# Five weight blocks of one projection group: low halves by an adding DMA instead of a VectorE subtraction

## The chip, the cores and the metric

The kernel runs on one core of a Trainium2 chip. The metric is the device time of one execution in microseconds (us). TensorE (PE) does the matrix products, VectorE (DVE), ScalarE (ACT) and GpSimd (POOL) work element by element, and SyncE (SP) issues the loads. Each engine runs its own list of instructions in order, and semaphores tie the lists together.

## The reference

One layer of an encoder on 256 tokens of width 4096, in float32. Cut to what matters here:

```python
h = rms_norm(x, norm_g)
u = h @ w_in                      # (256 x 4096) @ (4096 x 10240)
q, k, v, z = split(u, ...)        # k: 1024 columns, v: 1024 columns
o = windowed_attention(rms_norm(q), rms_norm(k), v, ...)
x = x + (o * silu(z)) @ w_out
x = x + (p @ w_proj) * sigmoid(rms_norm(x, ple_norm_g) @ w_gate)
```

The weights w_in, w_out and w_gate are read once each; the products with them are most of the work. The change lies in the product that gives the first 512 columns of v.

## The kernel before

**Products in two halves.** A float32 number a is split into a high half (a rounded to the matmul type float32r) and a low half (a minus its high half, rounded again). A product is then three matmuls: activations high by weights low, high by high, low by high. So each weight block must be there twice, as `w_hi` and as `w_lo`, before TensorE can use it.

**Blocks, ring and groups.** A weight block is 256 rows by 512 columns of a weight matrix, 512 KB, held as 128 partitions by 1024 numbers. A group g of 512 output columns takes 16 blocks (HALVES), numbered i = 0 to 15. The buffers `raw`, `w_hi` and `w_lo` have four slots each (RING), and block i uses slot i % 4. Groups 0 and 1 make the keys (in another tiling), group 2 (the first value group, which the change touches) and group 3 make v, group 4 the first queries, and later groups queries and gates by turns.

**The way of a block.**

- SP loads it into `raw` (`load`, line 391) once the low half of the block four before is made: it waits for `lo_done` to reach h - 3 for the block with running number h = 16 g + i. The loads stand in one queue, in order.
- ACT writes `w_hi` from `raw` (`hi_half`, line 570) when the load has landed (`raw_in`) and when TensorE has finished the block four before (`pe_half`).
- DVE writes `w_lo` = `raw` - `w_hi` (`lo_half`, line 1050) when `hi_done` has counted the block, and counts it in `lo_done`.
- PE runs 12 matmuls of 512 columns (`half`, line 1733, and `products`, line 1718) when `lo_done` has counted the block: two row tiles by two token tiles by three products. It accumulates in two banks of PSUM, and counts the block in `pe_half`.

**What else stands in the lists of group 2.** The order is written out by hand (ACT line 860, DVE line 1220, PE line 1816, POOL line 553). On ACT, blocks 2 to 7 are each followed by a scaling of activations (`scaled_x`, line 588), block 8 by `k_transposed` (line 654, which waits for transposes that TensorE does after block 5), and blocks 9 to 14 by `comb_high` (line 596). On DVE, the evacuation of the keys, their squares and sums, and from block 7 on the combinations of activations (`comb_x`, line 1079, and `comb_low`, line 1093) stand between the low halves; group 3 uses these combinations from its block 6 on. POOL raises mean squares to the power -1/2 (line 555, once for each half of the keys), and is idle in between.

Of the kernel before, what the change touches and what calls it, by code (L numbers as in the profile page):

```python
# [33 lines left out]
F32 = mybir.dt.float32  # L34
F32R = mybir.dt.float32r
I32 = mybir.dt.int32
ALU = mybir.AluOpType
# [8 lines left out]
N = 512  # L46
# [13 lines left out]
RING = 4  # L60
# [17 lines left out]
WARM = 20  # L78
LAST_PARTS = ((0, 0, 0, N), (1, 0, 0, N), (0, 1, 0, N), (1, 1, 0, N // 2), (1, 1, N // 2, N))
X_AFTER = (3, 4, 6, 10, 14, 18, 22)  # L80
G_V1, SEVEN = 3, {3: (6, 8, 10, 12), 4: (2, 4, 6, 8, 10, 12)}
COMBINED = (8, 10, 12, 6, 4, 2)
LIES_OVER = {6: 8, 4: 10, 2: 12}
# [108 lines left out]
def encoder_layer(nc, x, xT, pT, norm_gT, w_in, q_gT, k_gT, sink, w_out, ple_gT, w_gate, w_proj, out):  # L192
# [4 lines left out]
    with ctx:  # L197
# [121 lines left out]

        raw_in = [sem(f"raw_in{i}") for i in range(RING)]  # L320
        hi_done, lo_done = sem("hi_done"), sem("lo_done")
        pe_half = sem("pe_half")
        acc_free = sem("acc_free")
        x_first, x_second, w_first, w_second = sem("x_first"), sem("x_second"), sem("w_first"), sem("w_second")
# [48 lines left out]

        raw_in += [sem(f"raw_in{k}") for k in (4, 5)]

        def pair_quads(s, m):
            return table[s][m]

# [11 lines left out]
        def _(sp):  # L390
# [33 lines left out]
            for j in range(3, KT):  # L424
                load_keys(j)
                if j in X_AFTER:
                    k = X_AFTER.index(j) + 1
                    load_x(4 * k, 4, x_landed[k])
            with sp.Fori(2, G_Q0) as g:
                chunk(g, w_in, g * N + Q_W)  # L430
            chunk(G_Q0, w_in, 0)
            with sp.Fori(0, N_KV - 1) as c:
                chunk(c * 2 + G_Z(0), w_in, c * N + (Q_W + 2 * KV_W))
# [93 lines left out]
        @block.gpsimd  # L527
        def _(pool):
            pool.memset(ident[:, :], 0.0).then_inc(ident_zero, 1)
            pool.wait_ge(ident_zero, 1)  # L530
            pool.affine_select(out=ident[:, :], in_=ident[:, :], compare_op=ALU.not_equal, fill=1.0, base=0,
                               pattern=[[-1, P]], channel_multiplier=1).then_inc(ident_ready, 1)
            pool.memset(ones[:, :], 1.0).then_inc(consts_ready, 1)
            pool.memset(mhalf[:, :], -0.5).then_inc(consts_ready, 1)

            pool.iota(dist_i, pattern=[[-1, 3 * P]], base=P, channel_multiplier=1).then_inc(iota_ready, 1)
            pool.wait_ge(dist_neg, 1)
            pool.affine_select(out=dist, in_=dist, compare_op=ALU.is_ge, fill=MASKED, base=P + WINDOW,
                               pattern=[[-1, 3 * P]], channel_multiplier=1).then_inc(dist_mask, 1)
            pool.wait_ge(dist_mask, 1)  # L540
            pool.affine_select(out=dist, in_=dist, compare_op=ALU.is_ge, fill=MASKED, base=WINDOW - P,
                               pattern=[[1, 3 * P]], channel_multiplier=-1).then_inc(dist_mask, 1)
            pool.wait_ge(dist_mask, 2)
            for h in range(GROUP):
                last = pool.tensor_scalar(bias[:, h, :], dist, 2.0 ** (-8.0 * (h + 1) / (N_KV * GROUP)), None,
                                          ALU.mult)
            last.then_inc(bias_ready, 1)
            pool.wait_ge(consts_ready, 2)

            rstd_flat = rstd[:, :, :].rearrange("q t h -> q (t h)")  # L550
            pool.wait_ge(mean_ready, 1)
            pool.tensor_tensor(r[:, :], ssr[:, :], mhalf[:, 0:TOK], ALU.pow).then_inc(r_ready, 1)
            for e in range(2):
                pool.wait_ge(qk_mean, e + 1)
                pool.tensor_tensor(rstd_flat, ssq[:, :], mhalf[:, :], ALU.pow).then_inc(qk_rstd, 1)

            def group(c):
                pool.wait_ge(qk_mean, c + 3)
                pool.tensor_tensor(rstd_flat, ssq[:, :], mhalf[:, :], ALU.pow).then_inc(qk_rstd, 1)

            with pool.Fori(0, N_KV - 1) as c:
                group(c)
            group(N_KV - 1)
            pool.wait_ge(mean_ready, 2)
            pool.tensor_tensor(r[:, :], ssr[:, :], mhalf[:, 0:TOK], ALU.pow).then_inc(r_ready, 1)
# [3 lines left out]
        def _(act):  # L569
            def hi_half(g, i):  # L570


                act.wait_ge(raw_in[i % RING], g * (16 * HALVES // RING) + 16 * (i // RING + 1))
                if not (isinstance(g, int) and g == 0 and i < RING):
                    act.wait_ge(pe_half, g * HALVES + (i - RING + 1))
                nc.scalar.activation(w_hi[:, i % RING, :], raw[:, i % RING, :], ACT.Copy).then_inc(hi_done, 1)  # L576

            def hi_seven(g, i, n):

# [280 lines left out]
            for g in (2, 3, 4):  # L860
                for i in range(HALVES):
                    if g >= G_V1 and i in seven_steps(g):
                        hi_seven(g, i, seven_nth(g, i))
                    else:
                        hi_half(g, i)
                    if i == 8 and g <= 3:
                        k_transposed(g - 2)
                    elif i == 7 and g == 4:
                        act.wait_ge(qk_T, 2)
                        act.wait_ge(acc_free, 4)  # L870
                        split_kv(0)
                    if g == 2 and 2 <= i < 8:
                        scaled_x(COMBINED[i - 2])
                    elif g == 2 and 9 <= i < 15:
                        comb_high(COMBINED[i - 9])
                    elif g == 4 and i == 0:
                        scale_sums(G_V1, 0)
                    if g >= G_V1 and i == HALVES - 1:
                        copy_products(g, g * HALVES + seven_steps(g)[-1] + 1)
# [167 lines left out]

        @block.vector
        def _(dve):
            def lo_half(g, i):  # L1050

                dve.wait_ge(hi_done, g * HALVES + (i + 1))
                nc.vector.tensor_tensor(w_lo[:, i % RING, :], raw[:, i % RING, :],  # L1053
                                        w_hi[:, i % RING, :].bitcast(F32), ALU.subtract).then_inc(lo_done, 1)

            def sums_seven(g, i, n):

# [162 lines left out]
            for g in (2, 3, 4):  # L1220
                e = g - 2
                for i in range(HALVES):
                    if g >= G_V1 and i in seven_steps(g):
                        lo_seven(g, i, seven_nth(g, i))
                    else:
                        lo_half(g, i)
                    if i == 1 and g == 2:
                        dve.wait_ge(sq_total, 1)
                        nc.vector.tensor_scalar(ssr[:, :], bank[2][:, 0:TOK], 1.0 / D_MODEL, EPS, ALU.mult, ALU.add)\
                          .then_inc(mean_ready, 1)  # L1230
                    elif i == 3 and g == 2:
                        dve.wait_ge(r_ready, 1)
                    if i == 3 and g <= 3:
                        evacuate_keys(e)
                    elif i == (8 if g == 3 else 3):
                        evacuate(g - 1, (g - 1) % 2, [v_sb[:, t, (g - 3) * N:(g - 2) * N] for t in range(TOK)],
                                 sums7(G_V1) if g == 4 else None)
                    elif i == 4 and g <= 3:
                        qk_squares(e)
                        qk_sums(e)  # L1240
                    elif i == 6 and g <= 3:
                        dve.wait_ge(qk_rstd, e + 1)
                        nc.vector.tensor_tensor(
                            qk.rearrange("q t (h n) -> q (t h) n", n=HEAD_DIM),
                            qk.rearrange("q t (h n) -> q (t h) n", n=HEAD_DIM),
                            rstd[:, :, :].rearrange("q t h -> q (t h)").unsqueeze(2)
                                .to_broadcast([P, TOK * GROUP, HEAD_DIM]), ALU.mult).then_inc(k_normed, 1)
                    elif i == 8 and g == 4:
                        split_kv(0)
                    if g == 2 and 7 <= i < 13:  # L1250
                        comb_x(COMBINED[i - 7], i - 7)
                    if g == 2 and 10 <= i < 16:
                        comb_low(COMBINED[i - 10], i - 10)
                    if g >= G_V1 and i + 1 in seven_steps(g):
                        sums_seven(g, i + 1, seven_nth(g, i + 1))
                    elif g >= G_V1 and i == HALVES - 1:
                        add_products(g, g - G_V1, len(SEVEN[G_V1]) + (g - G_V1) * NQ7)
# [459 lines left out]
        def _(pe):  # L1717
# [14 lines left out]

            def half(g, i, pair):

                pe.wait_ge(lo_done, g * HALVES + (i + 1))
                products(acc[pair], lambda jj, t: aT_hi[:, 2 * i + jj, t * P:(t + 1) * P],
                         lambda jj, t: aT_lo[:, 2 * i + jj, t * P:(t + 1) * P], i, i == 0, i == HALVES - 1)

# [360 lines left out]
```

## Time and profile before

| | us |
|---|---|
| median of 3 runs | 1643.55 (1643.54 to 1644.08) |
| the profiled execution | 1644.54 |
| span of its trace | 1642.8 |
| PE busy | 1634.7 (100%) |
| DVE busy | 1347.0 (82%) |
| ACT busy | 959.5 (58%) |
| POOL busy | 29.4 (2%) |

The span is the stretch in which the trace has instructions. Matmuls are pipelined, so that the busy times of two neighbours overlap: a matmul of 512 columns is shown with 390 ns, though one begins every 227 ns. Group 2 runs on TensorE from 95.3 to 139.9 us, and is a 37th part of the span.

### The profile page before, as it was taken

How to read it: one execution, taken by the hardware profiler on the slowest of the kernel's cores; microseconds unless marked ns; L12 is line 12 of the kernel's file. 1: busy time of each engine (PE TensorE's matmuls, PEld its weight loads, DVE VectorE, ACT ScalarE, POOL GpSimd, SP SyncE). 2: the span in 40 equal slices, each digit the busy share in tenths (PEclk: the TensorE clock that was granted, in tenths of full speed). 3: DMA queues.
4: the chain of work that ended last, by engine and by line, in shares of the span. 5: the costliest groups of instructions: out<-in, count | busy, mean ns of one | idle time of the engine just before them, and what ended most of it. 6: DMA issues, size and time to landing. Idle time of an engine off the chain costs nothing.

```text
span 1642.8 us, 22407 instructions
## 1 busy us (share of the span) xinstructions
PE 1634.7 (100%) x7974; PEld 1380.5 (84%) x7974; DVE 1347.0 (82%) x1651; ACT 959.5 (58%) x1260; POOL 29.4 (2%) x27
## 2 busy tenths in 40 slices
PE   9999999999999999999999999999999999999998
PEld 7888888888888888888888888888888888888887
DVE  6778877868777786878778779989889978989898
ACT  6654555646555555655555656656566756566664
POOL 1010000000000000000000000000000000000000
PEclk9999999999999999999999999999999999999999
DMA  8766665656556565655656567766666575757664
GB/s 307 216 184 190 196 190 155 206 159 183 179 160 197 154 204 158 188 172 163 190 160 208 162 193 248 248 207 240 208 234 215 196 247 187 257 197 241 227 212 160
DMA packets 134374, 328.43 MB, mean 200 GB/s; under 512 B 10656, under 2 KB 15264, under 8 KB 134304
## 3 DMA queue, kind: packets, MB, share of 16 engines
q1 hardware_dynamic: 133168, 326.93, 63.3%
q8 instruction: 43, 0.70, 0.2%
q10 hardware_dynamic: 1136, 0.57, 0.1%
q14 instruction: 27, 0.22, 0.0%
HBM read 319.08 MB, written 8.39 MB: 199 GB/s over the span
## 4 chain that ended last, share of the span: by engine, by line
PE 99%; DMA 1%; DVE 0%; ACT 0%; SPq 0%; issue 0%
PE bank L1954 13%; PE bank L1956 13%; PE bank L1957 13%; PE bank L1725 13%; PE bank L1726 13%; PE bank L1727 13%; PE bank L1765 3%; PE bank L1764 3%; PE bank L1763 3%; PE bank L1799 2%; PE bank L1801 2%; PE bank L1800 2%; PE bank L1860 1%; PE bank L1780 1%; DMA raw<-in_w_in_dram 1%; PE bank L1772 1%
## 5 line engine op out<-in xcount | busy, mean ns | idle before, releaser
L1053 DVE TENSOR_TENSOR w_lo<-raw,w_hi 128x1024 fp32r<-128x1024 f32 x266 | 324.2, 1222 | 134.9 <-ACT w_hi L576 133.9
L576 ACT ACTIVATE w_hi<-raw 128x1024 fp32r<-128x1024 f32 x266 | 280.0, 1056 | 193.5 <-PE bank L1727 160.3
L1725 PE MATMUL bank<-w_lo,aT_hi 128*128 128x512 f32 x944 | 370.5, 393 | 0.0
L1726 PE MATMUL bank<-w_hi,aT_hi 128*128 128x512 f32 x944 | 368.2, 390 | 0.0
L1727 PE MATMUL bank<-w_hi,aT_lo 128*128 128x512 f32 x944 | 367.7, 389 | 0.0
L1954 PE MATMUL bank<-w_lo,aT_hi 128*128 128x512 f32 x668 | 260.6, 390 | 0.0
L1957 PE MATMUL bank<-w_hi,aT_lo 128*128 128x512 f32 x668 | 259.9, 389 | 0.0
L1956 PE MATMUL bank<-w_hi,aT_hi 128*128 128x512 f32 x668 | 259.9, 389 | 0.0
L718 ACT ACTIVATE w_hi<-raw 128x1024 fp32r<-128x1024 f32 (+1 forms) x126 | 132.7, 1057 | 150.7 <-PE bank L1957 133.3
L1727 PEld LDWEIGHTS bank<-w_hi,aT_lo 128*128 128x128 f32 x944 | 177.2, 188 | 37.5
L1725 PEld LDWEIGHTS bank<-w_lo,aT_hi 128*128 128x128 f32 x944 | 177.6, 188 | 34.2
L1726 PEld LDWEIGHTS bank<-w_hi,aT_hi 128*128 128x128 f32 x944 | 177.6, 188 | 33.5
L1404 DVE TENSOR_TENSOR w_lo<-raw,w_hi 128x1024 fp32r<-128x1024 f32 (+1 forms) x126 | 152.8, 1217 | 39.9 <-ACT w_hi L718 39.6
L1954 PEld LDWEIGHTS bank<-w_lo,aT_hi 128*128 128x128 f32 x668 | 125.4, 188 | 26.7 <-DVE w_lo L1404 0.8
L1957 PEld LDWEIGHTS bank<-w_hi,aT_lo 128*128 128x128 f32 x668 | 125.4, 188 | 26.1
L1956 PEld LDWEIGHTS bank<-w_hi,aT_hi 128*128 128x128 f32 x668 | 125.4, 188 | 25.6
L1404 DVE TENSOR_TENSOR w_lo<-arena,w_hi 128x1024 fp32r<-128x1024 f32 x96 | 113.1, 1220 | 7.5 <-ACT w_hi L718 7.2
L718 ACT ACTIVATE w_hi<-arena 128x1024 fp32r<-128x1024 f32 x96 | 99.8, 1062 | 31.7 <-DVE arena L1423 15.9
L585 ACT ACTIVATE PT_hi<-arena 128x1024 fp32r<-128x1024 f32 x26 | 27.6, 1061 | 78.2 <-DVE arena L1068 78.2
L1073 DVE TENSOR_TENSOR w_lo<-raw,w_hi 128x768 fp32r<-128x768 f32 x52 | 49.5, 953 | 7.3 <-ACT w_hi L583 7.3
L1799 PE MATMUL bank<-w_lo,aT_hi 128*128 128x512 f32 x128 | 50.1, 391 | 1.9 <-DVE w_lo L1146 1.1
L1801 PE MATMUL bank<-w_hi,aT_lo 128*128 128x512 f32 x128 | 49.9, 390 | 0.0
(373 smaller groups left out, 2738.2 us busy)
## 6 DMA issues: line engine op xcount, KB each, us to landing
raw<-in_w_in_dram SPq DMA_DIRECT2D x318, 512.0 KB, 3.6
raw<-in_w_out_dram SPq DMA_DIRECT2D x100, 512.0 KB, 4.3
raw<-in_w_gate_dram SPq DMA_DIRECT2D x90, 512.0 KB, 4.9
stage<-in_w_gate_dram SPq DMA_DIRECT2D x38, 512.0 KB, 5.1
stage<-in_w_out_dram SPq DMA_DIRECT2D x28, 512.0 KB, 5.1
out_dram<-arena SPq DMA_DIRECT2D x7, 1024.0 KB, 5.6
arena<-in_x_dram SPq DMA_DIRECT2D x4, 1024.0 KB, 8.4
stage<-in_xT_dram SPq DMA_DIRECT2D x7, 512.0 KB, 6.0
```

The costliest lines, as they stand in the source:

```text
L576: nc.scalar.activation(w_hi[:, i % RING, :], raw[:, i % RING, :], ACT.Copy).then_inc(hi_done, 1)
L718: nc.scalar.activation(dst[:, 0:N] if q.strassen and h == 0 else dst, src, ACT.Copy).then_inc(hi_done, 1)
L1053: nc.vector.tensor_tensor(w_lo[:, i % RING, :], raw[:, i % RING, :], w_hi[:, i % RING, :].bitcast(F32), ALU.subtract).then_inc(lo_done, 1)
L1404: nc.vector.tensor_tensor(dst, src, top, ALU.subtract).then_inc(lo_done, 1)
L1725: nc.tensor.matmul(outs[t][:, :], ahi, wlo, start=first and jj == 0, stop=False)
L1726: nc.tensor.matmul(outs[t][:, :], ahi, whi, start=False, stop=False)
L1727: last = nc.tensor.matmul(outs[t][:, :], alo, whi, start=False, stop=final and jj == 1)
L1799: nc.tensor.matmul(ps, ahi, wlo[:, cols], start=j == 0, stop=False)
L1801: last = nc.tensor.matmul(ps, alo, whi[:, cols], start=False, stop=j == KT - 1)
L1954: nc.tensor.matmul(ps, ahi, wlo, start=touched[k] == 0, stop=False)
L1956: nc.tensor.matmul(ps, ahi, whi, start=False, stop=False)
L1957: return nc.tensor.matmul(ps, alo, whi, start=False, stop=touched[k] == total[k])
```

## The change

In group 2 the blocks 7, 9, 11, 13 and 15 (`ADDED`) get their low half in another way. ACT, right after `w_hi`, writes a second tile: `w_lo` = -`raw`, rounded to the matmul type, which is the negated high half. It counts this in `minus_hi`. POOL waits for that count and issues a DMA that adds `raw` onto `w_lo`, within SBUF, 128 x 1024 numbers. Its landing counts 16 in `lo_added` of the slot. DVE leaves these five blocks out, and its next low half counts two in `lo_done`. TensorE waits for `lo_added` in place of `lo_done` in these blocks. SP waits for `lo_added`, beside the count in `lo_done`, before it loads over the `raw` slot of such a block; its loop over groups 2 and 3 is written out.

```diff
+G_V0, ADDED = 2, (7, 9, 11, 13, 15)
...
+        minus_hi, lo_added = sem("minus_hi"), {k: sem(f"lo_added{k}") for k in (1, 3)}
...
+        def added_count(i):
+
+            return 16 * sum(k <= i for k in ADDED if k % RING == i % RING)
...
-            with sp.Fori(2, G_Q0) as g:
-                chunk(g, w_in, g * N + Q_W)
+            for g in (G_V0, G_V1):
+                for i in range(HALVES):
+                    before = (g * HALVES + i - RING) % HALVES
+                    if (g * HALVES + i - RING) // HALVES == G_V0 and before in ADDED:
+                        sp.wait_ge(lo_added[before % RING], added_count(before))
+                    load(g * HALVES + i, i, w_in, g * N + Q_W)
...
                 pool.tensor_tensor(rstd_flat, ssq[:, :], mhalf[:, :], ALU.pow).then_inc(qk_rstd, 1)
+                for n, i in enumerate(ADDED if e == 0 else ()):
+                    pool.wait_ge(minus_hi, n + 1)
+                    pool.dma_start(w_lo[:, i % RING, :], raw[:, i % RING, :], accum_op=ALU.add)\
+                        .then_inc(lo_added[i % RING], 16)
...
+            def hi_negated(i):
+
+                nc.scalar.activation(w_lo[:, i % RING, :], raw[:, i % RING, :], ACT.Copy, scale=-1.0).then_inc(minus_hi, 1)
...
                         hi_half(g, i)
+                        if g == G_V0 and i in ADDED:
+                            hi_negated(i)
...
-            def lo_half(g, i):
+            def lo_half(g, i, done=1):
...
-                                        w_hi[:, i % RING, :].bitcast(F32), ALU.subtract).then_inc(lo_done, 1)
+                                        w_hi[:, i % RING, :].bitcast(F32), ALU.subtract).then_inc(lo_done, done)
...
+                    elif g == G_V0 and i in ADDED:
+                        pass
                     else:
-                        lo_half(g, i)
+                        lo_half(g, i, 2 if (g * HALVES + i - 1 - G_V0 * HALVES) in ADDED else 1)
...
-                pe.wait_ge(lo_done, g * HALVES + (i + 1))
+                if isinstance(g, int) and g == G_V0 and i in ADDED:
+                    pe.wait_ge(lo_added[i % RING], added_count(i))
+                else:
+                    pe.wait_ge(lo_done, g * HALVES + (i + 1))
```

## Rows read from the trace of the kernel before

**Rows 1.** The page: busy time of each engine (first line), chain by engine.

```profile
PE 1634.7 (100%) x7974; PEld 1380.5 (84%) x7974; DVE 1347.0 (82%) x1651; ACT 959.5 (58%) x1260; POOL 29.4 (2%) x27
...
PE 99%; DMA 1%; DVE 0%; ACT 0%; SPq 0%; issue 0%
```

**Rows 2.** Waits of PE, whole span: line, who released it, total, times, longest.

```profile
PE bank L1806 <- DVE kc_hi L1112: 1.2, 1, 1.2
PE bank L1799 <- DVE w_lo L1146: 1.1, 1, 1.1
PE bank L1799 <- DVE w_lo L1053: 0.8, 1, 0.8
```

**Rows 3.** Busy time by stretch: group 2 before and after its transposes.

```profile
core 0: us, PE busy (x) PEld busy (x) DVE busy (x) ACT busy (x) POOL busy (x), PEclk, DMA share, GB/s
95.30:111.80 16.50, 16.50 (x75) 13.58 (x75) 14.70 (x19) 10.24 (x16) 4.11 (x2) 1.00 0.63 189
112.50:139.90 27.40, 27.40 (x124) 22.71 (x123) 20.02 (x33) 14.87 (x18) 0.00 (x0) 1.00 0.64 186
```

**Rows 4.** Timeline of PE: first matmul of blocks 7, 9, 11, 13, 15.

```profile
115.37 0.39 PE L1725 MATMUL bank<-w_lo,aT_hi 128*128 128x512 f32 x1
...
120.81 0.39 PE L1725 MATMUL bank<-w_lo,aT_hi 128*128 128x512 f32 x1
...
126.25 0.39 PE L1725 MATMUL bank<-w_lo,aT_hi 128*128 128x512 f32 x1
...
131.69 0.39 PE L1725 MATMUL bank<-w_lo,aT_hi 128*128 128x512 f32 x1
...
137.13 0.39 PE L1725 MATMUL bank<-w_lo,aT_hi 128*128 128x512 f32 x1
```

**Rows 5.** Timeline of ACT, group 2: start, duration, idle before and its releaser.

```profile
106.58 1.06 ACT L576 ACTIVATE w_hi<-raw 128x1024 fp32r<-128x1024 f32 x1 [0.86 <-PE bank L1727]
107.54 0.89 ACT L593 ACTIVATE stage<-stage,g1T 128x256 f32<-128x256 f32 x2
...
112.84 1.27 ACT L654 ACTIVATE arena<-bank,kgT 128x512 f32<-128x512 f32 x2 [2.48 <-PE bank L1772]
113.99 1.06 ACT L576 ACTIVATE w_hi<-raw 128x1024 fp32r<-128x1024 f32 x1
114.94 0.63 ACT L601 ACTIVATE ext_stage<-stage 128x512 fp32r<-128x512 f32 x1
115.63 1.06 ACT L576 ACTIVATE w_hi<-raw 128x1024 fp32r<-128x1024 f32 x1
...
118.35 1.06 ACT L576 ACTIVATE w_hi<-raw 128x1024 fp32r<-128x1024 f32 x1 [1.14 <-PE bank L1727]
...
129.23 1.06 ACT L576 ACTIVATE w_hi<-raw 128x1024 fp32r<-128x1024 f32 x1 [1.14 <-PE bank L1727]
```

**Rows 6.** Groups by line, 95 to 140 us: the low halves on DVE.

```profile
L1053 DVE TENSOR_TENSOR w_lo<-raw,w_hi 128x1024 fp32r<-128x1024 f32 x17 | 20.7, 1222 | 8.2 <-ACT w_hi L576 8.2
```

**Rows 7.** Line 397, the loads of group 2 (95 to 140 us): issue to landing.

```profile
DMA to landing us min/median/max: 3.5/3.9/4.7
```

**Rows 8.** DMA issues, whole span: count, KB each, median us to landing.

```profile
out_dram<-arena SPq DMA_DIRECT2D x7, 1024.0 KB, 5.6
arena<-in_x_dram SPq DMA_DIRECT2D x4, 1024.0 KB, 8.4
...
out_dram<-arena SPq DMA_DIRECT2D x3, 256.0 KB, 2.0
```

**Rows 9.** POOL's powers, by line: busy, mean ns, idle before.

```profile
L559 POOL TENSOR_TENSOR rstd<-ssq,mhalf 128x8 f32<-128x8 f32 x8 | 13.5, 1682 | 737.2 <-DVE ssq L1204 737.2
...
L555 POOL TENSOR_TENSOR rstd<-ssq,mhalf 128x8 f32<-128x8 f32 x2 | 5.1, 2546 | 47.9 <-DVE ssq L1204 47.9
```

**Rows 10.** Timelines of DVE and POOL where line 555 first runs.

```profile
103.24 1.22 DVE L1053 TENSOR_TENSOR w_lo<-raw,w_hi 128x1024 fp32r<-128x1024 f32 x1
...
103.41 2.55 POOL L555 TENSOR_TENSOR rstd<-ssq,mhalf 128x8 f32<-128x8 f32 x1 [6.06 <-DVE ssq L1204]
```

## The prediction

> **What bounds the kernel now.** I read the page first: TensorE is busy for 1634.7 us of the 1642.8 us span, and the chain that ended last is 99% PE [rows 1]. The view of PE's waits says what could be saved: three waits in all, 3.1 us, at lines 1806 and 1799, the warm-up and the keys; none is at line 1725, the first matmul of a block from group 2 on [rows 2]. The table by stretch shows PE busy through both parts of group 2 with the clock at 1.00, and DVE busy for 20.0 of 27.4 us in the second part, so DVE has idle time there already [rows 3]. A DVE subtraction less therefore shortens nothing by itself; the change can only be free or cost something. What decides is whether the new chain delivers each low half before TensorE wants it. The timeline of PE gives these deadlines: blocks 7, 9, 11, 13 and 15 begin at 115.37, 120.81, 126.25, 131.69 and 137.13 us, 5.44 us for two blocks, 2.72 us for one [rows 4].
>
> **Part by part.**
>
> *VectorE* loses five subtractions of 1.22 us, 6.1 us [rows 6]. It waited for ACT and not PE for it, so this is worth nothing on the path. Its next low half counts two, so `lo_done` is right again one block later, sooner than the DMA lands; the loads' old wait on it never decides.
>
> *ScalarE* gains five writes of the size of `w_hi`: 1.06 us each, the next instruction starting 0.96 us after [rows 5]; 4.8 us in all. ACT has 1.1 us to spare before a block's write there, 0.9 us around block 7 [rows 5], so each one nearly fills a gap. The exception is block 9: its write waits behind the transposed keys of line 654 and starts only at 113.99 us, and block 10's, near 115.6 us before, moves to some 116.5 us. Its low half is due at 123.5 us, so that costs nothing.
>
> *When the negated copies are there.* The negated copy starts where the next ACT instruction stood: block 7 at 107.54 and done at 108.60 us; block 9 at 114.94, done at 116.00 us [rows 5]. Let D be the time from there until TensorE may go: the semaphore to POOL, POOL's issue, the adding DMA and its landing. The room is 115.37 - 108.60 = 6.77 us for block 7, and 120.81 - 116.00 = 4.81 us for block 9. Blocks 11 and 15, whose `w_hi` starts at 118.35 and 129.23 us, would have 5.88 and 5.86 us if their loads were in time.
>
> *The loads.* SP now holds the load of block 11 until the add of block 7 has landed (13 behind 9, 15 behind 11), and every load behind it in the queue waits too. A load takes 3.9 us to land [rows 7]. So a slot of `raw` has a cycle of its own: load 3.9, `w_hi` and negated copy 0.96 + 1.06 = 2.02, then D; TensorE uses up four blocks in 10.88 us. The cycle holds the pace up to D = 10.88 - 5.92 = 4.96 us.
>
> *D is not in the trace*: no DMA of POOL, none within SBUF and none that adds. From below, the quickest load of the same bytes takes 3.5 us [rows 7]; from above, the slowest kind of DMA with the double of bytes, the 1024 KB loads of x, takes 8.4 us [rows 8]. An adding DMA reads 512 KB twice, both from SBUF, and the nearest row is the store of 1024 KB out of SBUF: 5.6 us [rows 8]. I take D = 5.6 us, with POOL's issue in it; the queue is otherwise shared with the loads, which hold the DMA engines for 0.64 of this stretch [rows 3].
>
> The Trainium skill ("DMA: Bandwidth & Descriptors", section "Anatomy of one DMA — SWDGE (gpsimd) path") gives a DMA issued by GpSimd about 2.0 us plus its bytes at 436 GB/s, and "Collectives: The Full Stack" (section on the bandwidth ceiling) says that an adding DMA is bound by its two source reads and not by the addition. With 1 MB read that makes 2.0 + 2.4 = 4.4 us, an estimate from these two pages; the sum below would then be zero. No row here shows such a DMA.
>
> *The sum with D = 5.6.* Block 7: 108.60 + 5.6 = 114.2 us, in time. Block 9: 116.00 + 5.6 = 121.6 us, late by 0.79. Block 11: load issued at 114.2, landed at 118.1, `w_hi` at 118.35 as before, copy done at 120.4, added at 126.0, due at 126.25 + 0.79: in time. Block 13: load issued at 121.6, landed at 125.5, copy done at 127.5, added at 133.1; due at 131.69 + 0.79 = 132.48: late by 0.64. Block 15: load landed at 129.9, `w_hi` at 130.0 when TensorE has freed the slot, added at 137.6, due at 138.6: in time. Group 3 finds its loads late by 1 to 2 us, but has ordinary blocks again, with over 4 us between low half and use. Sum 0.79 + 0.64 = 1.4 us. For other values: the slot of 9 and 13 gives a total of 116.00 + 2D + 5.92 - 131.69 = 2D - 9.77, and the slot of 7, 11 and 15, once its loads end last, 108.60 + 3D + 11.84 - 137.13 = 3D - 16.69; the larger one counts. That is 0 up to 4.8 us, 1.4 at 5.6, 3.3 at 6.5, 5.8 at 7.5 and 8.5 at 8.4.
>
> The profiled execution took 1644.54 us, its span 1642.8 plus 1.7 around it; with 1.4 us more it would be 1646.0. The three runs have their median 1.0 us lower, 1643.55 us, so the forecast for a median is 1645.0 us. Two matters I count at nothing: SP's loop written out (SP waits for DVE before its loads anyway, and a load holds its queue for less than half a microsecond), and the clock, which is 1.00 throughout [rows 3] and has no stall here to learn from. If pauses of 0.8 us did lower it, a block of 2.72 us would take up to twice that at 1.2 GHz, so 2.7 us more for each block in that state.
>
> **The rivals.**
>
> *The add is hidden (D up to 4.8 us).* For it: the load of 512 KB lands in 3.9 us, and 256 KB out of SBUF in 2.0 us [rows 7, 8], so that the reads may run in parallel. Against it: two operands, and a software step on POOL. Time 1643.6 us. Chance 0.18.
>
> *The adding DMA is slow (D of 6.5 us and over): slower.* The place is TensorE's wait at the head of blocks 9, 13 and 15, the price 3.3 us at D = 6.5 (the point from which it decides) and 5.8 us at 7.5, so 1649.3 us. For it: the DMA engines are already held for 0.64 of the stretch; two blocks take 5.44 us, in which two loads hold them for 0.64 x 5.44 = 3.5 us, and an add that costs as much as two loads would bring this to 7.0 us, more than there is. The loads of 1024 KB take 8.4 us [rows 8]. POOL is also slow to do things beside DVE: the same power of 128 x 8 takes 2.55 us at line 555 and 1.68 at line 559 [rows 9], and at line 555 it began at 103.41 us, while a DVE subtraction begun at 103.24 was running [rows 10]. Against it: an SBUF to SBUF add doesn't share memory outside the core with the loads. Chance 0.43.
>
> The Trainium skill ("SBUF — State Buffer", section "Who interferes with whom") has the rule behind that last row: GpSimd and a VectorE instruction with two SBUF inputs exclude each other when GpSimd reads SBUF, the second to begin waiting out the first; the 0.9 us between the two powers agrees. The page lets VectorE hold up the writing of DMA descriptors only in its two-port modes, which these subtractions don't have; were they held up all the same, D would be 5.6 + 0.9 = 6.5 us and the total 3.3 us, just at the mark.
>
> *The change saves time: faster.* It would take a wait of TensorE on DVE in group 2, or a quicker pace of matmuls beside a quieter DVE. The waits show none [rows 2], and 3.3 us would be 7% of a group whose blocks come at an even 2.72 us [rows 4]. Time 1640 us. Chance 0.04.
>
> **How the numbers follow.** What a measurement can tell from no change is about 0.2%, 3.3 us. The forecast (D from 4.8 to 6.5, time 1643.6 to 1646.9, 1645.0 at 5.6) has a chance of 0.35; with the hidden add, 0.53 lies within 0.2%. The slow add has 0.43, the gain 0.04. Its range reaches from the hidden add less the scatter of the runs, 1643.2, to the upper bound of D, 1643.55 + 8.5 = 1652.0; outside lie the gain and an add over 8.4 us.
>
> **What would show it.** Right: in the waits of PE a new line, 1725, at two or three of the five blocks, under 1 us each, 9 and 13 the first ones; all else as before, DVE with 6 us less and ACT with 5 us more. The adds land 5 to 6 us after the negated copies; SP waits for the adds before the loads of blocks 11, 13 and 15. Wrong: no wait of PE (D under 4.8), or waits of 1 to 3 us at each of blocks 9 to 15 and a lower granted clock after them (D over 6.5), or a change in the pace of the matmuls.

## The result and the profile after

The changed kernel is slower: a median of 1648.69 us over 7 runs (1646.81 to 1650.64) against 1643.96 us for the kernel before in the same series (1643.54 to 1645.27). The ratio of the runs is 1.0026, 95% interval 1.0017 to 1.0036, so 4.3 us; the two medians lie 4.7 us apart. The time lies inside the stated range, but the forecast was a loss of 1.4 us, too small to be told from none. Ratios here and below are of the fast runs and not the quotient of the two medians; one run of e4, 3155.06 us at a mean clock of 0.872, was slow and is not in its ratio.

The profiled execution took 1648.69 us with a span of 1646.9 us. Busy time and the queues of DMA, from the page (the queue line: packets, MB, share of 16 engines' span):

```profile
PE 1637.6 (99%) x7974; PEld 1382.4 (84%) x7974; DVE 1340.8 (81%) x1646; ACT 963.6 (59%) x1265; POOL 33.5 (2%) x32
...
q1 hardware_dynamic: 133168, 326.93, 62.9%
q0 software_dynamic: 720, 2.62, 0.9%
```

DVE lost 6.2 us and ACT gained 4.1 [rows 1], where the prediction has 6 and 5. The queue q0 is new, and holds the adds: 0.9% of 1646.9 us is 14.8 us for five, 3.0 us of all 16 engines for each. A load costs 62.9% x 1646.9 us x 0.524 MB / 326.93 MB = 1.7 us, on the mean of its queue.

The waits of PE, and of its weight loads, that the change brought (the kernel before had none at line 1725 [rows 2], which is line 1747 here):

```profile
PE bank L1747 <- DMA w_lo<-raw: 2.1, 2, 1.8
...
PEld bank L1747 <- DMA w_lo<-raw: 3.7, 4, 2.2
```

The weight load of a matmul has a wait of its own in the trace, which begins some 0.4 us before the one shown for the matmul (0.68 against 0.25 us at block 9); so the second line counts more waits than the first. Where they are, in the timeline of PE:

```profile
122.15 0.50 PE L1747 MATMUL bank<-w_lo,aT_hi 128*128 128x512 f32 x1 [0.25 <-DMA w_lo<-raw]
...
135.37 0.50 PE L1747 MATMUL bank<-w_lo,aT_hi 128*128 128x512 f32 x1 [1.81 <-DMA w_lo<-raw]
...
141.16 0.50 PE L1747 MATMUL bank<-w_lo,aT_hi 128*128 128x512 f32 x1
```

These are blocks 9, 13 and 15, against 120.81, 131.69 and 137.13 us before [rows 4]. In this execution group 2 began 0.92 us later than in the execution profiled before (95.86 against 94.94 us, TensorE's first instruction after the keys). Here the first nine matmuls of the keys ran at half the pace, and there they didn't. That is scatter of the start and not of the change: without any add of POOL (e8 below) group 2 began at 96.02 us. With 0.92 taken off, block 9 is late by 0.42, block 13 by 2.76 and block 15 by 3.11 us.

I use one measure for every kernel below: **the extra of group 2**, the time from that first instruction to the first matmul of 256 columns in group 3, less the 62.03 us that it takes before (94.94 to 156.97). Here it is 161.15 - 95.86 - 62.03 = 3.26 us. It leaves the start and the rest of the kernel out.

The chain that ended last shows how the lateness is handed on. Pieces of it in group 2 (start, duration, what):

```profile
115.03 0.95 ACT w_hi L590
115.98 0.95 ACT w_lo L594
116.93 0.30 issue
117.23 4.87 DMA w_lo<-raw
122.11 0.02 issue
122.12 6.33 DMA raw<-in_w_in_dram
...
134.66 6.45 DMA w_lo<-raw
```

The negated copy of block 9 is done at 116.93; POOL issues the add 0.30 us later; it lands at 122.1 us; only then may SP load block 13 over the slot, and that load takes 6.33 us, where loads took 3.9 before [rows 7]. The timeline of POOL has the five issues (start, duration, idle before), and DMA issues from short windows have their landings (KB, us): first the add of 9, then the add of 11 with the load of 13, then the load of 14.

```profile
109.82 1.06 POOL L568 DMA_DIRECT2D w_lo<-raw  x1 [2.93 <-ACT w_lo L594]
117.23 0.86 POOL L568 DMA_DIRECT2D w_lo<-raw  x1 [6.36 <-ACT w_lo L594]
121.58 0.85 POOL L568 DMA_DIRECT2D w_lo<-raw  x1 [3.48 <-ACT w_lo L594]
130.78 0.86 POOL L568 DMA_DIRECT2D w_lo<-raw  x1 [8.35 <-ACT w_lo L594]
134.66 0.85 POOL L568 DMA_DIRECT2D w_lo<-raw  x1 [3.02 <-ACT w_lo L594]
```

```profile
w_lo<-raw POOLq DMA_DIRECT2D x1, 512.0 KB, 4.9
...
w_lo<-raw POOLq DMA_DIRECT2D x1, 512.0 KB, 6.2
raw<-in_w_in_dram SPq DMA_DIRECT2D x1, 512.0 KB, 6.3
...
raw<-in_w_in_dram SPq DMA_DIRECT2D x1, 512.0 KB, 7.2
```

From issue to landing the five adds took 4.7, 4.9, 6.2, 4.5 and 6.4 us: 4.5 to 4.9 when no load began beside them, over 6 when two held loads were let go within about a microsecond of the issue. The table by stretch shows the cost to the DMA engines, for the part of group 2 behind the transposes:

```profile
core 0: us, PE busy (x) PEld busy (x) DVE busy (x) ACT busy (x) POOL busy (x), PEclk, DMA share, GB/s
...
113.40:144.20 30.80, 28.69 (x124) 22.55 (x123) 13.49 (x29) 17.38 (x22) 3.43 (x4) 1.00 0.87 226
```

The DMA share is 0.87, and was 0.64 [rows 3]; the clock stayed at 1.00 here.

### The profile page after: what moved, and what is told of

Same layout as the page of the kernel before. It is cut to its first block, busy times and chain, and to the rows that moved or that the text cites. A ratio compares the mean times of both kernels' runs of the same rounds, so it can differ in the third digit from the quotient of the medians.

```text
span 1646.9 us, 22323 instructions
## 1 busy us (share of the span) xinstructions
PE 1637.6 (99%) x7974; PEld 1382.4 (84%) x7974; DVE 1340.8 (81%) x1646; ACT 963.6 (59%) x1265; POOL 33.5 (2%) x32
## 3 DMA queue, kind: packets, MB, share of 16 engines
q1 hardware_dynamic: 133168, 326.93, 62.9%
## 4 chain that ended last, share of the span: by engine, by line
PE 97%; DMA 1%; ACT 1%; DVE 0%; issue 0%; SPq 0%; ACTq 0%
PE bank L1979 13%; PE bank L1981 13%; PE bank L1982 13%; PE bank L1747 13%; PE bank L1748 13%; PE bank L1749 13%; PE bank L1790 3%; PE bank L1789 3%; PE bank L1788 3%; PE bank L1824 2%; PE bank L1826 2%; PE bank L1825 2%; PE bank L1885 1%; PE bank L1805 1%; DMA w_lo<-raw 1%; DMA raw<-in_w_in_dram 1%
## 5 line engine op out<-in xcount | busy, mean ns | idle before, releaser
L1073 DVE TENSOR_TENSOR w_lo<-raw,w_hi 128x1024 fp32r<-128x1024 f32 x261 | 317.9, 1222 | 144.7 <-ACT w_hi L590 143.5
L1748 PE MATMUL bank<-w_hi,aT_hi 128*128 128x512 f32 x944 | 368.2, 390 | 0.0
L1749 PE MATMUL bank<-w_hi,aT_lo 128*128 128x512 f32 x944 | 367.7, 390 | 0.0
L1982 PE MATMUL bank<-w_hi,aT_lo 128*128 128x512 f32 x668 | 259.9, 389 | 0.0
L1981 PE MATMUL bank<-w_hi,aT_hi 128*128 128x512 f32 x668 | 259.9, 389 | 0.0
L1825 PE MATMUL bank<-w_hi,aT_hi 128*128 128x512 f32 x128 | 50.5, 395 | 0.0
```

The lines of the kernel that those rows point to most:

```text
L1748: nc.tensor.matmul(outs[t][:, :], ahi, whi, start=False, stop=False)
L1749: last = nc.tensor.matmul(outs[t][:, :], alo, whi, start=False, stop=final and jj == 1)
L1825: nc.tensor.matmul(ps, ahi, whi[:, cols], start=False, stop=False)
L1981: nc.tensor.matmul(ps, ahi, whi, start=False, stop=False)
L1982: return nc.tensor.matmul(ps, alo, whi, start=False, stop=touched[k] == total[k])
```

## The experiments

Each kernel is timed against the kernel before, run on the same chip in the same series. "Extra" is the measure above, from its one profiled execution. In e3, e4, e6 and e10 the interval reaches down to 1 or below it, so there only the extra shows a loss.

| run | adds | median us (before) | ratio, 95% interval | extra us |
|---|---|---|---|---|
| e1 | 7 | 1643.71 (1643.88) | 1.0000, 0.9991 to 1.0009 | 0.01 |
| e2 | 7, 11, 15 | 1643.71 (1643.88) | 1.0001, 0.9992 to 1.0010 | 0.01 |
| e3 | 9, 13 | 1644.30 (1643.88) | 1.0003, 0.9994 to 1.0012 | 0.41 |
| e4 | all five, copy first | 1646.03 (1643.88) | 1.0008, 0.9999 to 1.0018 | 1.59 |
| e5 | 7, 9, 13, 15 | 1649.18 (1643.92) | 1.0032, 1.0019 to 1.0044 | 5.41 |
| e6 | five copies, no addition | 1645.12 (1643.92) | 1.0009, 1.0000 to 1.0018 | 1.19 |
| e7 | five, read from HBM | 1647.46 (1643.92) | 1.0021, 1.0012 to 1.0030 | 4.59 |
| e8 | none, ACT's copies alone | 1644.20 (1643.92) | 1.0000, 0.9991 to 1.0009 | 0.00 |
| e9 | 13, 15 | 1647.86 (1643.68) | 1.0022, 1.0013 to 1.0031 | 4.11 |
| e10 | five, no load held back | 1644.49 (1643.68) | 1.0005, 0.9996 to 1.0014 | 1.43 |
| e11 | e10, copy first | 1646.30 (1643.68) | 1.0017, 1.0008 to 1.0026 | 0.63 |
| e12 | the changed kernel again | 1647.89 (1643.68) | 1.0026, 1.0017 to 1.0035 | 3.77 |

**One add, at block 7.**

```diff
-G_V0, ADDED = 2, (7, 9, 11, 13, 15)
+G_V0, ADDED = 2, (7,)
```

> Only block 7 gets its low half by the adding DMA; 9, 11, 13 and 15 go back to VectorE. Theory A (the loss is TensorE waiting for adds that land late, in blocks whose room is too small): block 7 has 6.8 us of room, the add needs about 5 us from the negated copy, and only one load is held back; no wait of TensorE at line 1747, time within 1 us of before (ratio 1.000). Theory B (a fixed cost of POOL's DMA queue, outside group 2): most of the 4 to 5 us stays with one add, ratio about 1.0025.

Nothing is lost, so POOL's DMA queue has no fixed price outside group 2, and SP's loop written out is free: theory B falls.

**Three adds in slot 3, two adds in slot 1.** The same line with `(7, 11, 15)`, then with `(9, 13)`.

> Blocks 7, 11 and 15 alone, all in slot 3 of the ring; every add has at least 5.9 us of room and the late start of block 9 is gone. Theory A with the load time of the prediction (3.9 us): chain 108.6 + 3 D + 11.84 ends at 137.3 with D = 5.6, so a loss of 0 to 0.5 us. Theory A with loads slowed to 6.3 us beside an add: up to 2 us of loss at block 15. Theory C (every add costs its share, whatever the block: 4.5/5 = 0.9 us each): 2.7 us.

> Blocks 9 and 13 alone, slot 1. Theory A: this pair carries the loss. Block 9 late by about 0.4 us as in the changed kernel; block 13 late by 2 D + L - 13.67 in all, that is 0.6 to 1.4 us with loads of 3.9 us undisturbed, 2.5 to 3 us if the load behind the add of block 9 still takes 6.3 us. Theory C: 2 x 0.9 = 1.8 us, in equal shares.

Three adds cost nothing, two cost 0.4 us, and all five cost 3.3 to 3.8: theory C, a share for each add, falls, and the loss of the whole isn't the sum of its parts. Line 568 of the first and then of the second run, issue to landing:

```profile
DMA to landing us min/median/max: 4.7/4.8/4.8
...
DMA to landing us min/median/max: 4.6/4.6/4.7
```

Adds four blocks apart land in 4.6 to 4.8 us, every one. With 0.3 us from the copy to POOL's issue that makes D = 5.0. For blocks 9 and 13 alone the prediction's working then has block 9 late by 5.0 - 4.81 = 0.2 us and block 13 in time (with its load at the 3.8 us that it took there), and 0.41 was measured, all of it at block 9; the claim of this run's expectation that the pair carries the loss is wrong. The held loads started together here too: three, let go within a microsecond by the add of 9, landed in 3.8, 4.7 and 5.6 us. With no add issued beside them, the first was as quick as in the kernel before (3.9 us).

**The negated copy before the high half.** PE and SP then also wait for `hi_done` of the block, and ACT's waits for the load and for the free slot go ahead of the copy.

```diff
-                        hi_half(g, i)
                         if g == G_V0 and i in ADDED:
-                            hi_negated(i)
+                            hi_negated(g, i)
+                        hi_half(g, i)
```

> All five blocks, but ACT writes the negated copy before the high half, so that each add starts 0.95 us sooner and each load held back by one is free 0.95 us sooner; the work is the same. Theory A: 0.95 us off at block 9 (its 0.4 us go) and twice that off the chain 9 to 13, so about 2 us of the loss go, ratio near 1.001. Theory D (the DMA engines have no more to give in this stretch): an earlier start of the adds only shifts the queue, loss stays at 3 to 5 us.

Half of the extra goes, as theory A has it: 1.59 us for 3.26 and 3.77. Block 9 is in time. The rest is one wait at block 13 (1.2 us): the load of 13 was let go at 119.8 us, and still took 6.0 us beside the add of 11, which took 5.6.

**Without block 11.** `ADDED = 2, (7, 9, 13, 15)`.

> Four adds: 7, 9, 13 and 15, so that none is in flight when the add of block 9 lands and the held loads of blocks 13 and 14 start. Theory E (the loss is a collision: the add of 11, 6.2 us instead of 4.7, beside the loads of 13 and 14, 6.3 and 7.2 us instead of 3.9): the load of 13 takes 4 to 5 us again, block 13 is in time or late by under 0.5 us, loss 0.4 to 1 us (ratio 1.0002 to 1.0006). Theory C (a share for each add): 4/5 of the loss stays, 3.4 us.

A miss, and the most useful one. The part about block 13 held: its load took 3.8 us and it was in time. But block 15 was then late, and the extra of 5.41 us is larger than the 3.26 and 3.77 of the changed kernel (by their ratios, 1.0032 and 1.0026, the two aren't told apart). Issues at 131 to 132 us:

```profile
raw<-in_w_in_dram SPq DMA_DIRECT2D x2, 512.0 KB, 6.3
w_lo<-raw POOLq DMA_DIRECT2D x1, 512.0 KB, 8.7
```

The add of 13 landed at 130.9 us and let go three loads; the add of 15, issued at 131.18, ran beside them and took 8.7 us. TensorE waited 3.0 us, and then worked at half speed for a while (windows before, in and after the wait):

```profile
133.00:137.00 4.00, 3.94 (x18) 2.94 (x16) 0.99 (x1) 0.72 (x1) 0.00 (x0) 1.00 0.99 275
136.70:139.90 3.20, 0.24 (x2) 0.00 (x0) 1.30 (x2) 1.69 (x2) 0.00 (x0) 1.00 0.66 132
140.00:144.00 4.00, 4.00 (x11) 3.12 (x12) 1.05 (x1) 0.00 (x0) 0.00 (x0) 0.58 0.76 241
144.00:148.00 4.00, 4.00 (x19) 3.29 (x18) 2.23 (x3) 1.62 (x2) 0.00 (x0) 1.00 0.75 283
```

The third number from the right, PEclk, fell to 0.58 for 4 us, and 11 matmuls began in the time of 18 or 19. So the collision isn't tied to block 11. It comes where an add is issued about when the add two blocks before it lands, so that the loads which the first one held start together beside the second. Blocks 7 and 9 are two apart and don't collide: the copy of 9 is late, and its add was issued 2.7 us after the add of 7 had landed, here and in the changed kernel.

**Copies in place of adds.** The addition is left out; waits and order are the same.

```diff
-                    pool.dma_start(w_lo[:, i % RING, :], raw[:, i % RING, :], accum_op=ALU.add)\
+                    pool.dma_start(w_lo[:, i % RING, :], raw[:, i % RING, :])\
```

> All five as in the changed kernel, but the DMA copies raw onto w_lo instead of adding it, so it reads 512 KB once and not twice; the addition is left out, the waits are the same. Theory F (the second read makes the add long and crowds the loads): a copy lands in 3.5 to 4 us where the undisturbed add took 4.7, loads of 13 and 14 in 4 to 5 us, loss under 1 us. Theory G (the time of the DMA is issue, writing and landing, whatever it reads): 4.5 us and more, loss 3 to 4 us as with the add.

Undisturbed copies land in 2.9 and 3.1 us where adds took 4.5 to 4.9, and the page has

```profile
q0 software_dynamic: 720, 2.62, 0.5%
```

so 0.5% x 1643.9 / 5 = 1.6 us of the engines for each, half of an add. Theory F holds in kind: the second read makes the add long. But even copies collided (the one of 13 took 6.6 us beside three loads), and 1.2 us stayed.

**The add from HBM.** SP waits for `minus_hi` and not for `lo_added` before it loads over the slot.

```diff
-                    pool.dma_start(w_lo[:, i % RING, :], raw[:, i % RING, :], accum_op=ALU.add)\
+                    pool.dma_start(w_lo[:, i % RING, :].rearrange("q (a n) -> q a n", a=2),
+                                   w_in[2 * P * i:2 * P * (i + 1), G_V0 * N + Q_W:(G_V0 + 1) * N + Q_W]
+                                   .rearrange("(a q) n -> q a n", q=P), accum_op=ALU.add)\
```

> All five, but the add reads the weights once more from HBM and not from raw, so that SP may load over the slot as soon as ACT has written the negated copy: the loads are no longer held back by an add; the adds' own work on the DMA engines stays, and group 2 reads 2.6 MB more. Theory E/A (the price comes through the held loads that start together): block 9 late by 0.4 to 1 us, block 13 by under 1 us, loss 0.5 to 1.5 us. Theory D (the DMA engines have no more to give): adds of 6 us and more, loss 4 us or more.

A miss: these adds took 5.8 to 9.4 us, the first of them already 6.1, and PE waited at three blocks (in all, times, longest):

```profile
PE bank L1749 <- DMA w_lo<-in_w_in_dram: 3.7, 3, 2.2
```

It gives theory D its due: an add that reads HBM beside the loads is slow without any load held back by an add. It doesn't tell the two apart for the change itself, since the add is another one. The profiled execution was also the longest of its 11 (1650.48 us).

**ACT's copies alone.** VectorE subtracts as before, after `minus_hi`; no DMA of POOL.

> Only ScalarE's part: it writes the five negated copies into w_lo, VectorE waits for each and writes the low half over it as before; no DMA of POOL. ACT's gaps of 0.9 to 1.1 us hide the 0.96 us of each: loss 0 (ratio 1.000). If ACT's extra writes were the cause, through later high halves: up to 5 x 0.96 = 4.8 us, 1 to 4 us expected.

No extra at all: ACT's five writes are hidden, as the prediction had it.

**Blocks 13 and 15 alone.** `ADDED = 2, (13, 15)`.

> Two adds again, but of blocks 13 and 15, two apart, where the earlier run had 9 and 13, four apart. Theory E, mended after the run without block 11 (an add lands about when the add two blocks later is issued and sets the held loads free at once: the two collide): the add of 13 lands in 4.7 us, that of 15 in 6 to 9 us beside two or three loads; TensorE waits 1 to 3 us at block 15, loss 1 to 3 us or more if the clock falls. By count (theory C) or by bytes (theory D) it is the same as 9 and 13, a loss of 0.5 us.

Two adds two blocks apart cost 4.11 us, two adds four blocks apart 0.41 (e3): the same count, the same bytes, another spacing. The intervals of the two ratios don't meet. The load let go and the add of 15 beside it, then the clock (after the wait, and later):

```profile
raw<-in_w_in_dram SPq DMA_DIRECT2D x1, 512.0 KB, 5.7
w_lo<-raw POOLq DMA_DIRECT2D x1, 512.0 KB, 7.9
```

```profile
138.50:143.00 4.50, 4.50 (x13) 3.54 (x14) 0.21 (x1) 0.00 (x0) 0.00 (x0) 0.62 0.79 253
143.00:147.00 4.00, 4.00 (x19) 3.31 (x18) 2.55 (x3) 2.12 (x2) 0.00 (x0) 1.00 0.74 251
```

TensorE waited 2.2 us at block 15; the matmuls behind began every 0.43 us in place of 0.23 for some 3.5 us, and that is the other 1.8 us of the 4.11.

**Buffers of their own for the five blocks.** They are loaded into four free stretches of 128 x 1024, block 15 into that of block 7, so that no load waits for an add of four blocks before.

```diff
+        own_raw = [at(2048, 1024), at(3072, 1024), at(7680, 1024), stage[:, 0:1024]]
...
-                    before = (g * HALVES + i - RING) % HALVES
-                    if (g * HALVES + i - RING) // HALVES == G_V0 and before in ADDED:
-                        sp.wait_ge(lo_added[before % RING], added_count(before))
+                    if g == G_V0 and i == ADDED[4]:
+                        sp.wait_ge(lo_added[ADDED[0] % RING], added_count(ADDED[0]))
```

> All five adds, SBUF to SBUF as in the changed kernel, but the five blocks are loaded into buffers of their own (four free stretches of 128 x 1024, block 15 takes block 7's again), so that no load waits for the add of the block four before. Theory E: loads come one at a time, 4 to 5 us each, adds land in about 5 us; block 9 stays late by about 0.4 us (its room is 4.8 us), the others have 5.9 us; loss 0.3 to 1 us. Theory D (the DMA engines can't carry adds and loads together, bunched or not): adds of 6 us and more, loss 2 to 4 us.

The extra falls from 3.3 and 3.8 to 1.43 us. PE's waits, the adds (issue to landing), and the engines from 105 to 140 us:

```profile
PE bank L1754 <- DMA w_lo<-arena: 0.5, 2, 0.3
```

```profile
DMA to landing us min/median/max: 4.9/5.8/6.3
```

```profile
105.00:140.00 35.00, 34.52 (x154) 27.57 (x153) 19.81 (x39) 22.33 (x27) 4.49 (x5) 1.00 0.95 267
```

So the loads held by an add carry more than half of the extra, 1.8 to 2.3 us of it. What the rest comes from isn't shown. Theory D would have it: the DMA engines are held for 0.95 of this stretch (0.82 of the same stretch in the changed kernel), and the adds of 11, 13 and 15 take 5.8 to 6.3 us. But the loads don't come one at a time, as the expectation had it. SP still waits for `lo_done`, and DVE's next low half counts two at once, so that loads start in pairs, here those of 13 and 14, right after block 10's low half (done at 117.72 us) and before the add of 11 (issued at 119.58):

```profile
117.74 0.37 SPq L411 DMA_DIRECT2D stage<-in_w_in_dram  x1
118.15 0.65 SPq L411 DMA_DIRECT2D raw<-in_w_in_dram  x1
```

No run has all five adds with evenly spaced loads, so the two aren't told apart.

**Both remedies together.**

> The run before together with the negated copy ahead of the high half: every add has 0.95 us more room, 5.8 us at block 9 and 6.8 us elsewhere. Theory E: no wait of TensorE, time as before, ratio 1.000, and not below it: TensorE had no wait there to lose. Theory D: 1 to 3 us stay.

A miss that stays open. The profiled execution has an extra of 0.63 us and one wait of 0.2. But it took 1644.73 us, the second quickest of 11 that reach to 1650.30; the median is 2.6 us above before. Its adds landed in

```profile
DMA to landing us min/median/max: 4.5/6.0/6.9
```

with 6.8 us of room, so a slightly longer add is late in it too; the longest run has a mean clock of 0.997, as if a wait had cost the clock. What those runs lost no trace here shows, and the share of the held loads rests on e10 alone.

**The changed kernel again.**

> The changed kernel once more, for a second profile. The same waits at blocks 9, 13 and 15 with their sizes shifted among them, 2 to 5 us in all; the add of block 11 and the loads of 13 and 14 again over 6 us; ratio 1.0020 to 1.0035.

The same ratio. Its waits:

```profile
PE bank L1747 <- DMA w_lo<-raw: 2.8, 3, 1.8
```

Block 11 waits here too, by 0.9 us, with its add at 7.1 us; the load of 13 took 6.8 us, block 13 waited 1.8. So the sizes move among the blocks from one execution to the next. The extra of 3.26 and 3.77 us accounts for most of the 4.3 us by the ratio. In the two profiled executions the start and group 2 are the whole difference to the one profiled before: 0.92 + 3.26 us of 4.1 between the spans, and 3.77 - 0.41 of 3.2. Neither had a fall of the clock in group 2. The slowest runs of both series have a mean clock of 0.998 and 0.999, but 0.999 stands beside quick runs too (1643.12 us before), so whether the clock has a part in them isn't shown.

No version beats the kernel before; the best, e1 and e2, equal it.

## Why the prediction was right and where it was wrong

**The time is in the range because the range is wide.** It spans the forecast and the rival of the slow add. The loss is three times the forecast of 1.4 us, and 1648.69 us lies above 1646.9, in the stretch that the prediction leaves to that rival, with a chance of 0.43 against 0.35 for its own forecast. The place was foreseen, blocks 9 and 13 first; the size wasn't, and the wait of 1.81 us at block 13 is over the "under 1 us each". Two slips in the sums change nothing: the total at D = 6.5 is 3.2 us and not 3.3, and the room of block 15 is 5.88 us and not 5.86.

**TensorE is the bound, and a DVE subtraction less is worth nothing: right.** Where no add is late (e1, e2, e8), the extra is 0.00 to 0.01 us with up to 3.7 us less on DVE.

**ACT's copies and SP's loop at nothing: right** (e8, e1).

**D, right on the mean and wrong as a constant.** The prediction took 5.6 us from the store of 1024 KB. Measured from the end of the copy, with 0.3 us before the issue, it was 5.0, 5.2, 6.5, 4.8 and 6.7 us for the five blocks, 5.6 on the mean. Undisturbed it is about 5.0, so that the mean came out at the value of another kind of DMA is luck. The estimate of 4.4 us by the Trainium skill ("DMA: Bandwidth & Descriptors", section "Anatomy of one DMA — SWDGE (gpsimd) path", and "Collectives: The Full Stack", on the bandwidth ceiling) is near the 4.5 to 4.9 us from issue to landing, and copy against add (1.6 and 3.0 us of the engines) bears out the rule of the two reads; for an add beside let-go loads, 5.6 to 8.7 us, that sum is too low.

**Block 9 late by 0.79:** measured 0.42, since D was 5.2 there. Right in kind.

**The term that failed is the load of 3.9 us in the slot's cycle.** "Block 13: load issued at 121.6, landed at 125.5": it was issued at 121.2 and landed at 127.5 (122.12 and 128.45 less the 0.92 of the late start), 6.3 us later. The working let the held loads start undisturbed; in truth they start when an add lands, two or three at once, about when the next add, two blocks behind, is issued. With the measured values the prediction's own formula comes out: 116.00 + 5.2 + 6.3 + 2.02 + 4.8 - 131.69 = 2.6 us, and block 13 was late by 2.76. Block 15, forecast in time, became late by a further 0.35 us for the same reason (add of 6.4 us) and because its copy stood behind block 13's late writes in ACT's list: done at 133.5 (134.38 less 0.92), where the prediction has 132.0.

**The rival of the slow add** had the place (heads of blocks 9, 13 and 15) and a price that fits (3.3 us at D = 6.5), and its argument of two loads and an add that want 7.0 us in 5.44 pointed at the right thing: I kept it as a rival and didn't carry it into the load's 3.9 us. But the add isn't slow by itself; e2 and e3 show it at 4.7, and in the changed kernel only two of the five had a D of 6.5 or over.

**The power held up by DVE** (0.9 us) has no counterpart in the adds: POOL's issues of 0.85 to 1.06 us came 0.3 us after the copy, beside a busy DVE.

**The clock:** in group 2, waits of up to 1.8 us left it at 1.00; waits of 2.2 and 3.0 us (e9, e5) were followed by stretches of some 4 us with a mean granted clock of 0.58 to 0.62, most of it at half pace (the lower level, 1.2 GHz). The length of the wait alone doesn't settle it: at the head of the kernel a wait of 1.84 us in e8 was followed by 0.52 from 8 to 11 us, and one of 1.74 us in e12 by 1.00. The price that the prediction named only in case of it is real: 1.8 us, where it has 2.7 for each block in that state.

## What to carry to other kernels

Work moved from the list of an engine with idle time onto the DMA queues isn't free because that engine is off the path: add up what the queues are held for in that stretch (two loads of 1.7 us and an add of 3.0 in 5.44 us is over the top), and don't carry a transfer's time from a quiet stretch into a full one. A transfer that keeps a buffer busy holds the next loads back and then lets them go together, so check what is issued just then. Where several such transfers are wanted, their spacing against the ring decides here: three of them four blocks apart cost nothing, two of them two blocks apart cost 4.1 us, 1.8 of it by the clock.

## What the runs showed that I had not expected

- An adding DMA of 512 KB within SBUF takes 4.5 to 5.3 us when no load begins beside it (5.3 in e4) and up to 8.7 us beside three loads; the plain copy took 2.9 to 3.1 and up to 6.6.
- POOL issues an add in 0.85 us (the first in 1.06) and a copy in 0.54.
- After a wait of TensorE of 2.2 us (e9) the granted clock was lowered for 3.4 us, at a cost of 1.8 us, nearly the wait's own price again.
